# Norms as fused VectorE operations, wider weight units and new orders in the front part and the output projection of a decoder trunk

**Trace summary.** How to read it: one execution, slowest core, us unless ns; L and a number is a source line. 1 busy time by engine, 2 the same in 40 slices (tenths; PEclk the granted TensorE clock), 3 DMA queues, 4 the chain that set the end, 5 groups by cost and what they waited for, 6 DMA issues and landing times.

```text
span 1989.8 us, 30580 instructions; the slowest of 8 cores (1977.8 to 1989.8 us)
## 1 busy us (share of the span) xinstructions
PE 1808.6 (91%) x12016; PEld 1133.2 (57%) x12049; DVE 905.7 (46%) x1357; ACT 458.5 (23%) x772; POOL 416.9 (21%) x208
## 2 busy tenths in 40 slices
PE   1799876999999969988699999999999999999985
PEld 1699543666666648865345454556565655555632
DVE  4563355444444449583054545342515152433169
ACT  3574444333333332062000000000000000000122
POOL 4454110111111029158400000000000000000025
PEclk9899988999999989989799999999999999999988
DMA  9541954788888599617464948455355354453423
GB/s 206 132 139 28 89 54 37 67 77 75 75 74 76 58 207 162 85 11 90 87 124 91 164 91 143 105 76 85 43 86 69 59 85 65 64 85 51 77 64 138
DMA packets 298704, 178.81 MB, mean 90 GB/s; under 512 B 142905, under 2 KB 287473, under 8 KB 293299
## 3 DMA queue, kind: packets, MB, share of 16 engines
q0 software_dynamic: 257792, 115.35, 48.5%
q1 hardware_dynamic: 40481, 61.11, 9.9%
q10 hardware_dynamic: 292, 0.40, 0.1%
HBM read 274.22 MB, written 17.97 MB: 147 GB/s over the span
## 4 chain that ended last, share of the span: by engine, by line
PE 80%; DVE 8%; issue 5%; DMA 3%; POOL 2%; ACT 2%; DVEq 0%; ACTq 0%; SPq 0%; POOLq 0%
PE ps L678 18%; PE ps L760 16%; PE ps L763 16%; PE ps L800 16%; PE ps L504 6%; DVE arC L1103 4%; PE ps L720 3%; PE ps L661 2%; DMA arC<-xp 1%; DMA arC<-xo 1%; DVE arC L1138 1%; PE ps L621 1%; ACT arC L813 1%; POOL rsamp L1538 1%; PE ps L487 1%
## 5 line engine op out<-in xcount | busy, mean ns | idle before, releaser
L678 PE MATMUL ps<-arB,slots 128*128 128x363 bf16 (+1 forms) x2304 | 380.9, 322 | 2.7 <-ACT arC L813 2.7
L1103 DVE TENSOR_TENSOR arA<-misc,ps 128x363 bf16<-128x363 f32 x132 | 70.3, 533 | 579.3 <-ACT misc L813 579.3
L678 PEld LDWEIGHTS ps<-arB,slots 128*128 128x128 bf16 x2304 | 224.0, 99 | 135.3 <-issue 16.8
L813 ACT ACTIVATE misc<-ps 128x363 f32<-128x363 f32 (+4 forms) x149 | 69.1, 464 | 890.4 <-PE ps L763 889.9
L1103 DVE TENSOR_TENSOR arC<-arC,ps 128x512 f32<-128x512 f32 x320 | 218.4, 686 | 89.5 <-PE ps L800 66.4
L800 PE MATMUL ps<-slots,arA 128*128 128x512 bf16 (+1 forms) x988 | 246.6, 381 | 2.6 <-DVE arC L1103 1.1
L760 PE MATMUL ps<-arB,slots 128*128 128x363 bf16 (+1 forms) x1296 | 217.3, 322 | 19.4 <-DVE arA L1103 18.5
L763 PE MATMUL ps<-arB,slots 128*128 128x363 bf16 (+1 forms) x1200 | 197.3, 318 | 0.0
L760 PEld LDWEIGHTS ps<-arB,slots 128*128 128x128 bf16 x1296 | 126.6, 99 | 97.2 <-issue 25.4
L800 PEld LDWEIGHTS ps<-slots,arA 128*128 128x128 bf16 (+1 forms) x1008 | 95.3, 99 | 131.3 <-issue 28.9
L800 PE MATMUL ps<-arA 128*128 128x512 bf16 (+1 forms) x563 | 151.4, 380 | 15.4 <-DMA slots<-w_down 8.9
(11 more groups left out here) (164 smaller groups left out, 1844.9 us busy)
## 6 DMA issues: line engine op xcount, KB each, us to landing
slots<-w_in POOLq DMA_DIRECT2D x55, 512.0 KB, 9.2
arC<-xo SPq DMA_DIRECT2D x16, 1024.0 KB, 8.5
slots<-w_down POOLq DMA_DIRECT2D x14, 1024.0 KB, 9.7
slots<-w_gate POOLq DMA_DIRECT2D x13, 1024.0 KB, 13.7
slots<-w_up POOLq DMA_DIRECT2D x12, 1024.0 KB, 9.4
arA<-w_up POOLq DMA_DIRECT2D x9, 1024.0 KB, 9.5
arC<-xp SPq DMA_DIRECT2D x8, 1024.0 KB, 9.8
arA<-w_gate POOLq DMA_DIRECT2D x8, 1024.0 KB, 13.4
```

Of the source, the lines that this page charges most:

```text
L678: ins = e.matmul(ps[:, gi, 0:c1 - c0], lhsT=wv[:, k, :], rhs=xnT[:, k, c0:c1], start=(k == 0), stop=(k == KC - 1))
L813: return e.activation(out=out, in_=in_, func=func, bias=bias, scale=scale)
L1103: return e.tensor_tensor(out=out, in0=in0, in1=in1, op=op)
```

**Starting point.**

| what | before |
|---|---|
| time, median of 3 | 1992.46 us |
| the profiled execution | 1991.35 us, span 1989.8 us, cores 1977.8 to 1989.8 us |
| granted TensorE clock, slowest core | 0.964 |
| PE busy in 0 to 50, 50 to 100, 100 to 200 us | 9.29, 40.02, 100.00 us |
| PE busy in 200 to 300 us | 78.96 us |
| PE busy in 700 to 750, 850 to 900, 900 to 950, 950 to 1000 us | 33.87, 40.72, 41.71, 31.55 us |
| statistics of 512 columns on VectorE, mean | 680 ns, four for a tile |
| one bias of a 128x2048 tile on GpSimd in the front part, mean | 4521 ns |

**Computes.**

```python
def _layer(x, S0, buf, n_lead, ...):              # x has gone through an input LayerNorm
    proj = x @ w_in                               # 2048 -> 7168
    q, zf, v, g, gate_b, gate_c, xin = split(proj)
    logf = logaddexp(log(lb), log1p(-lb) + log_sigmoid(zf + b_f))
    k = (1 - lb) * sigmoid(-zf)
    # per head (8 of 128 x 128): S_t = diag(f_t) S_{t-1} + k_t v_t^T ; o_t = S_t^T silu(q_t), in chunks
    o, S = _gla_chunked(silu(q), k, v, logf, S0)
    o_a = rmsnorm(o) * gnorm_g * silu(g)
    y_b = gate_b * conv3(gate_c * xin)            # causal depthwise, width 3
    mix = concat([o_a, y_b]) @ w_o                # output projection, 2048 x 2048
    h = layernorm(ALPHA * x + mix, ln1_g, ln1_b)
    ff = (silu(h @ w_gate) * (h @ w_up)) @ w_down # 2048 -> 5632 -> 2048
    return layernorm(ALPHA * h + ff, ln2_g, ln2_b), S, new_buf
```

**Patch.**

- Input norm: the subtraction of the mean and the gain become one fused operation on VectorE, the scaling with 1/std and the bias a second one. ScalarE keeps the small operations that make 1/std, GpSimd has no part of it.
- v: a weight unit is 1024 rows by 512 columns ("half"), and a product is 16 matmuls of 512 columns where it was 32 of 256. GpSimd issues two units at the start, the next two after the second tile's gain, and the first gate unit after the seventh tile's bias.
- The key-value products of the tokens ahead alternate between banks 4 and 5.
- Output projection: units of the same "half" shape, the first of them in a slot of its own that is loaded right after the last head's queries are scaled; the order of the 16 parts of a product changes (part 7 late). The residual is made by two fused operations on VectorE, in the order of RES_ORDER, where ScalarE, VectorE and GpSimd made it; its loads are issued in another order and place.
- The ln1 norm: two fused operations on VectorE, interleaved with the last additions; ScalarE rescales the residual, and GpSimd adds its bias later. The transposes are spread over the last output products and the first four gate steps. The samples' steps begin with step 21.

```diff
+LN1_T_WO = {4: 0, 6: 1, 8: 2}
+LN1_T_GU = {0: [3], 1: [4, 5], 2: [6], 3: [7, 8]}
+RES_ORDER = [0, 1, 2, 3, 4, 5, 6, 8, 7]
...
-SAMP_STEPS = [13 + 2 * j for j in range(16)]
+WO_K = [0, 1, 2, 3, 4, 5, 6, 8, 9, 10, 11, 12, 13, 14, 7, 15]
+SAMP_STEPS = [21 + 2 * j for j in range(16)]
...
-        units.append(("col", 256, "w_in", 2048 + 256 * u))
+        units.append(("half", 512, "w_in", (2048 + 512 * (u // 2), 1024 * (u % 2))))
...
-        units.append(("col", 256, "w_o", 256 * n))
+        units.append(("half", 512, "w_o", (512 * (n // 2), 1024 * (n % 2))))
...
-WO_SLOTS = [2, 0, 1, 5, 6, 7, 2, 0]
+M_R0 = 16
+WO_SLOTS = [2, M_R0, 0, 5, 6, 7, 2, 0]
...
             def v_group(n):
...
+                for k in range(KC):
+                    u = 2 * half + k // 8
+                    if t == 0 and k % 8 == 0:
                         w_wait(e, u)
+                    ins = e.matmul(ps[:R, n % 4, 0:512], lhsT=xT[:, k, c0:c0 + R], rhs=unit_view(u)[:, k % 8, :],
+                                   start=(k == 0), stop=(k == KC - 1))
...
             def pre_kv(h, r):
+                k = 3 * h + r
                 e.wait_ge(ps_gk.sem, ps_gk.at[(h, r)])
-                if r > 0:
-                    e.wait_ge(ps_S.sem, ps_S.at[(h, 4 * r - 1)])
+                if r == 2:
+                    e.wait_ge(ps_S.sem, ps_S.at[(h, 3)])
                 elif h > 0:
-                    e.wait_ge(ps_S.sem, ps_S.at[(h - 1, 8)])
+                    e.wait_ge(ps_S.sem, ps_S.at[(h - 1, 7 + r)])
...
+                    ins = e.matmul(ps[:, 4 + k % 2, (c % 4) * 128:(c % 4 + 1) * 128], lhsT=kt[:R, c % 4, :],
...
+            def ln0_out(t):
+                q, R = t % 4, LN_ROWS[t]
...
+                fused(xst[t % 3][:R], xst[t % 3][:R], mv_[q][:R, 0:1], lnA[:R], ALU.subtract, ALU.mult).then_inc(ln_g.sem)
...
+                if t >= 2:
+                    e.wait_ge(ln_T.sem, ln_T.at[t - 2])
+                e.wait_ge(ln_rs.sem, ln_rs.at[t])
+                e.wait_ge(ln_g.sem, ln_g.at[t])
+                fused(hb0[t % 2][:R], xst[t % 3][:R], sm_[q][:R, 0:1], lnB[:R], ALU.mult, ALU.add).then_inc(ln_b.sem)
...
+            def resid_in(t):
+                R = OWN_TILES[t][1]
+                rs = resid[t][:R]
+                e.wait_ge(ld_r[t], 16)
+                fused(rs, rs, mvs[:R, t, 1:2], lnA[:R], ALU.add, ALU.mult).then_inc(r_g.sem)
+                e.wait_ge(r_g.sem, r_g.at[t])
+                fused(rs, rs, mvs[:R, t, 0:1], lnB[:R], ALU.mult, ALU.add).then_inc(r_b.sem)
+
+            def ln1_out(t):
+                R = OWN_TILES[t][1]
+                e.wait_ge(n_ag.sem, n_ag.at[t])
+                fused(resid[t][:R], resid[t][:R], mvn[:R, t, 0:1], lnA[:R], ALU.subtract, ALU.mult).then_inc(n_g.sem)
...
+                fused(hb[t % 2][:R], resid[t][:R], smn[:R, t, 0:1], lnB[:R], ALU.mult, ALU.add).then_inc(n_b.sem)
...
+            ln1_in(0)
+            ln1_in(1)
+            for t in range(4):
+                ln1_out(t)
+                ln1_in(2 * t + 2)
+                if t < 3:
+                    ln1_in(2 * t + 3)
+            ln1_out(4)
+            gate_product(0)
+            ln1_out(5)
+            ln1_out(6)
+            gate_product(1)
+            ln1_out(7)
+            ln1_out(8)
+            gate_product(2)
...
-            load_units(0, U_ZP + 1)
+            load_units(0, 2)
...
+            e.wait_ge(ln_g.sem, ln_g.at[1])
+            load_units(2, 4)
+            e.wait_ge(ln_b.sem, ln_b.at[6])
+            load_units(U_ZP, U_ZP + 1)
...
-            load_units(U_WO, U_WO + 3)
+            e.wait_ge(q_a.sem, q_a.at[7])
+            load_units(U_WO + 1, U_WO + 2)
+            load_units(U_WO, U_WO + 1)
+            load_units(U_WO + 2, U_WO + 3)
             e.wait_ge(b_fm.sem, b_fm.at[(7, 2)])
-            load_units(U_WO + 3, U_WO + 6)
...
+            load_units(U_WO + 3, U_GROWN)
             e.wait_ge(wo_fm.sem, wo_fm.at[35])
...
+            load_units(U_GROWN, U_GROWN + 4)
+            e.wait_ge(n_b.sem, n_b.at[8])
             for t in range(3):
                 ln1_resid(t)
```

More of the change, by code:

```diff
@@ L158 @@
 LN1_READY = {0: 2, 2: 5, 4: 8}
-SAMP_STEPS = [13 + 2 * j for j in range(16)]
+LN1_T_WO = {4: 0, 6: 1, 8: 2}
+LN1_T_GU = {0: [3], 1: [4, 5], 2: [6], 3: [7, 8]}
+RES_REGION = [2, 1, 7, 3, 4, 5, 6, 0]
+RES_ORDER = [0, 1, 2, 3, 4, 5, 6, 8, 7]
+WO_ADDS = [0, 1, 2, 3, 4, 5, 6, 8, 9, 10, 11, 12, 13, 7] + list(range(14, 36))
+WO_K = [0, 1, 2, 3, 4, 5, 6, 8, 9, 10, 11, 12, 13, 14, 7, 15]
+SAMP_STEPS = [21 + 2 * j for j in range(16)]
 def dn_first(g):
@@ L347, in build_nc @@
         grs = rsamp[:, 1024:1536]; gon = rsamp[:, 1536:2048]
-        resid = [words(2048 * j, 2048) for j in range(8)] + [rsamp[:]]
+        resid = [words(2048 * j, 2048) for j in RES_REGION] + [rsamp[:]]
         lnA = misc[:, 0:2048]; lnB = misc[:, 2048:4096]
@@ L384, in unit_view @@
                 return flat.rearrange("p (m k c) -> p m k c", m=2, k=KC)
+            if kind == "half":
+                return flat.rearrange("p (k c) -> p k c", k=8)
             if kind == "col":
@@ L405, in build_nc @@
         ln_lg = sig("ln_lg", range(NLN + 18)); ln_rs = sig("ln_rs", range(NLN + 18)); ln_nb = sig("ln_nb", range(NLN + 18))
-        ln_xn = sig("ln_xn", range(NLN + 19)); ln_g = sig("ln_g", range(NLN)); ln_b = sig("ln_b", range(NLN))
+        ln_xn = sig("ln_xn", range(19)); ln_mo = sig("ln_mo", range(9)); ln_g = sig("ln_g", range(NLN)); ln_b = sig("ln_b", range(NLN))
         ln_T = sig("ln_T", range(NLN)); ln_ea = sig("ln_ea", range(NLN))
-        w_ld = [sem("w_ld%d" % i) for i in range(16)]
+        w_ld = [sem("w_ld%d" % i) for i in range(17)]
         pv_fm = sig("pv_fm", range(36)); pv_ev = sig("pv_ev", range(36))
@@ L437, in build_nc @@
         ld_r = [sem("ld_r%d" % i) for i in range(9)]
[L438 to L441, removed]
+        r_g = sig("r_g", RES_ORDER); r_b = sig("r_b", RES_ORDER)
+        wo_fm = sig("wo_fm", range(36)); wo_ad = sig("wo_ad", WO_ADDS)
+        n_bn = ln_bn.part(NLN, 9); n_lg = ln_lg.part(NLN, 9); n_rs = ln_rs.part(NLN, 9)
+        n_xn = ln_xn.part(0, 9); n_T = sig("n_T", range(9)); n_ea = sig("n_ea", range(9))
         n_bf = sig("n_bf", range(9)); n_gs = sig("n_gs", range(19)); n_bs = sig("n_bs", range(17)); y_bl = sig("y_bl", range(2)); n_ag = ln_ag.part(NLN, 9); y_ag = ln_ag.part(NLN + 9, 9); n_g = n_gs.part(0, 9); n_b = n_bs.part(0, 9)
@@ L447, in build_nc @@
         u_km = sig("u_km", range(16)); u_kv = sig("u_kv", range(16)); u_de = sig("u_de", range(16)); u_S = sig("u_S", range(16))
-        y_bn = ln_bn.part(NLN + 9, 9); y_mv = ln_mv.part(NLN + 9, 9); y_lg = ln_lg.part(NLN + 9, 9); y_rs = ln_rs.part(NLN + 9, 9)
-        y_nb = ln_nb.part(NLN + 9, 9); y_xn = ln_xn.part(NLN + 9, 10); y_g = n_gs.part(9, 10); y_b = n_bs.part(9, 8)
+        y_bn = ln_bn.part(NLN + 9, 9); y_mv = ln_mv.part(NLN, 9); y_lg = ln_lg.part(NLN + 9, 9); y_rs = ln_rs.part(NLN + 9, 9)
+        y_nb = ln_nb.part(NLN, 9); y_xn = ln_xn.part(9, 10); y_g = n_gs.part(9, 10); y_b = n_bs.part(9, 8)
         st_y = sem("st_y")
@@ L497, in v_group @@
                     e.wait_ge(pv_ev.sem, pv_ev.at[n - 4])
-                for i in range(2):
-                    u = 2 * half + i
-                    if t == 0:
+                for k in range(KC):
+                    u = 2 * half + k // 8
+                    if t == 0 and k % 8 == 0:
                         w_wait(e, u)
[L502 to L505, removed]
+                    ins = e.matmul(ps[:R, n % 4, 0:512], lhsT=xT[:, k, c0:c0 + R], rhs=unit_view(u)[:, k % 8, :],
+                                   start=(k == 0), stop=(k == KC - 1))
                 ins.then_inc(pv_fm.sem)
@@ L649, in tensor_program @@
                     ln0_T(t)
+                if t == 0:
+                    e.wait_ge(sct_a, 1)
+                    e.wait_ge(vec_c, 1)
                 for n in v_step(t):
@@ L716, in tensor_program @@
                         e.wait_ge(wo_ad.sem, wo_ad.at[m - 8])
[L717 to L721, removed]
+                    for k in WO_K:
+                        if t == 0 and k % 8 == 0:
+                            w_wait(e, U_WO + 2 * n + k // 8)
+                        if k == 7 and m in (0, 4):
+                            e.wait_ge(a_out.sem, a_out.at[(7, m // 4)])
+                        elif k == 15 and m == 0:
+                            e.wait_ge(b_y.sem, b_y.at[(7, 2)])
+                        ins = e.matmul(ps[:R, wo_bank(m), :], lhsT=aT[:, k, c0:c0 + R], rhs=unit_view(U_WO + 2 * n + k // 8)[:, k % 8, :],
+                                       start=(k == 0), stop=(k == 15))
                     ins.then_inc(wo_fm.sem)
-                    if n == 3 and t >= 4:
-                        ln1_T(t - 4)
-            e.wait_ge(wo_ad.sem, wo_ad.at[35])
+                    if n == 3 and t in LN1_T_WO:
+                        ln1_T(LN1_T_WO[t])
             def samp_kv(j):
@@ L754, in gate_up @@
```

(139 more changed lines are left out.)

73 lines of the change are left out of this document (18 added, 55 removed).

**Outcome.** Faster: a run takes 0.79% less time than it did.

The changed kernel takes 1972.82 us (median of 20 runs; 1990.98 us before, 20 runs). The ratio is 0.9921, with a 95% interval of 0.9905 to 0.9938.

The account below looks back on a forecast made before the run. The prediction took TensorE to do the work, so only its waits could be won; gains of 18, 6, 12, 2, 8 and 14 us sum to 60 us, the feed-forward part unchanged: 1932 us, range 1908 to 1962 us.

Parts of the forecast that it names:

- five waits of TensorE: TensorE's waits: input norm's bias 37.2 us, state additions 19.8, first output weights 16.1, ln1 bias 15.2, a gate product 18.5.
- the 18.5 us wait: Gate product, said to be held back by VectorE behind the samples' first step; samples from step 21 win 14 us.
- ln1 without GpSimd: The ln1 norm: about half of its 15.2 us wait goes, 8 us, as VectorE does two fused operations a tile.
- The early output unit: Start of the output projection: loading the first output weights earlier wins 12 of the 16.1 us wait.
- VectorE falling behind TensorE: All three norms on VectorE: 1 us more per input tile and residual, 4 us per ln1 tile; about 2000 us.
- The input norm: Front: fewer weights ahead of the first inputs and no GpSimd step win 18 of 37.2 us; VectorE then limits.
- The second key-value bank: Key-value products: most of the 19.8 us wait goes, but the gate-to-keys chain takes the larger part back; 6 us won.
- The 512-column units: Output projection: wider matmuls, 224 ns for 512 columns against 114 ns for 256, win 2 us over its 1152.

**Why the prediction had the direction right and the size wrong.**

The forecast was 1932 us: 60 us off five waits of TensorE. The measured gain is 18 us, 1990.98 to 1972.82. The main cause lies behind the output projection: from the last output product to the end of the 18.5 us wait at the eleventh gate product, 22 us were booked as gain (8 + 14), and this stretch became 10 us longer (medians over cores). The front was booked with 24 us (18 + 6) and won 11.7. The output projection was booked with 14 us (12 + 2) and won 14.2. (Each stretch is a median over the cores of one execution of each kernel; together they come to 15.8 us.) The waits were priced one by one, each by the name that the list of waits gives it, and behind most of them stood something that the change did not shorten.

- **The step that failed outright: the 18.5 us wait was put down to the samples' first step on VectorE, and 14 us were booked for moving these steps.** The list of waits names the last link, a product on VectorE that waits for an activation. Behind it ScalarE was waiting 26.4 us for a store of the convolution state that stood in the sync engine's queue behind the last residual bias on GpSimd. The change left this queue as it was, and the wait is 18.5 us in both traces. With that store alone put ahead of the queue's wait, the wait vanished, and the time behind the own blocks fell by 19 us (1255.0 to 1236.0).
- **ln1 without GpSimd: 8 us were booked, and together with the 18.5 us wait, which stayed, the stretch behind the last output product became 10 us longer.** The term halved GpSimd's wait, because VectorE would do two operations a tile, and put the copies, the order of the transposes and the gate weights at nothing. Of the 16.6 us of waits for GpSimd's bias on core 0, 6.1 lay in the projection and 10.5 behind it; now 14.8 us of waits for ScalarE's copies and the second ln1 operation lie behind it, with two more tiles to transpose and slower matmuls behind the waits. On the three slowest cores TensorE also waits 5.5 to 6.7 us for gate weights, for which it never waited before. With the first of VectorE's two operations left out, four cores took 102.3 to 103.4 us for this stretch, and the other four, waiting 4.7 to 9.6 us for gate weights, took 109.3 to 112.4 us; the cores' mean span gained only about 2 us. With the rescaling taken off ScalarE it gained 2.7 us, which three runs don't set clear of their scatter. So no single engine's work is the cause; how much of the 10 us the order of the transposes makes, and how much the weights that are now issued five at a time, stays open.
- **The early output unit: 12 us were booked, and the wait for weights went from 16.1 us to nothing, but a second limit stood right behind it.** VectorE adds each product to a residual that it must make first. Two fused operations of 2.36 us for each of nine residuals, begun only when the bias arrives, give one addition per 5.3 us against 3.45 us for a product, and TensorE now waits 14.1 us for additions. With one of the two operations left out this wait fell to 0.5 us, and the time behind the own blocks fell by 13.1 us (1255.0 to 1241.9). Whether an earlier bias would do the same wasn't run. In the kernel before the same additions came one per 6.6 us, mostly covered by the late weights. That the projection won its 14 us all the same is in part luck: on core 0, 6.1 us of waits for GpSimd's bias and the transposes of two tiles left it at the same time. The prediction named VectorE falling behind TensorE as the way to a loss, and left it out of the sum (its terms there add up to 63 us, which makes about 1995 us and not 2000).
- **The input norm: 18 us were booked, and v ended 7.9 us earlier.** The estimate for VectorE was right (8 us a tile; 7.8 in the trace, and a fused operation 2.34 us against 2.5 estimated). The error was to take the start as free to move by half of the wait. In place of 37.2 us of waits for GpSimd's bias stand 10.2 us for VectorE's norm and 16.3 us for v weights; in the first 60 us the DMA engines moved 231 to 234 GB/s at a share of 0.97 to 1.07, and the fourth v unit landed at 66.3 us on core 0. With all of these units issued at the start the kernel took 1972.07 us, the same, so their order isn't the cause; that their bytes are is the reading that is left, not one that a run has shown.
- **The second key-value bank: 6 us were booked, and v's end to the end of the own blocks became 3.8 us shorter.** The wait for the state additions went from 19.8 to 3.0 us; the wait for the keys ahead of them rose from 6.0 to 22.2. The mechanism, a chain of gate and keys that takes the larger part back, was as forecast; only the size was off.
- **The 512-column units: 2 us were booked**, and 219 to 224 ns for 512 columns against twice 114 ns bear that out.

With the front part of the change alone the cores' mean span was 12.1 us shorter than in the kernel before (1969.2 against 1981.3 us, over the cores with a granted clock of 0.963 and more), about two thirds of the whole.

**What to carry to other kernels.**

Before a wait is booked as gain, ask what its releaser had waited for, engine by engine and through the DMA queues, until the chain leaves the code that is changed; a wait of the same length in two traces, at another time in each, suggests a loop that moves along with the stage. Then look at more than one core: here the slowest cores waited for weights that came in time on core 0. And ask which buffer fills next: a consumer that was slower than its producer all along shows no wait while something else holds the producer back, and its own pace (here one addition per 5.3 us) is what the change leaves.

**What the runs showed that was not expected.**

VectorE and GpSimd took turns in the kernel before: in the norm behind the projection, on core 3, a gain of 128x2048 took 2.29 us alone and 4.85 to 4.91 us while GpSimd made biases of 4.52 us, and the two repeated in 6.87 us. The Trainium skill, page "SBUF — State Buffer", section "SBUF: two separate sides", says that the two share a port pair that one holds for a whole instruction while the other blocks, for VectorE operations with two inputs in SBUF; the trace agrees. In the changed kernel, with GpSimd idle there, the operations took 2.28 to 2.36 us throughout.

Short waits cost clock as well: behind a wait of 4.3 us at the first gate product, 16 matmuls of 363 columns took 5.01 us on core 3 of the changed kernel, where later ones take 2.6; on core 0 the mean granted clock of 850 to 900 us was 0.83, between the two levels of 1.2 and 2.4 GHz (0.5 and 1).
